# Even mixer's output projection by columns with 512 moving columns; pooled means and the first final norm in fewer vector operations

**Profiler page.** The page is one execution under the profiler, slowest core; times in us unless marked ns, Lnnn a source line. Parts: engine busy times, 40 slices in busy tenths (PEclk is TensorE's granted clock), DMA queues, the critical chain, the costliest instruction groups (busy, mean ns, idle before and its releaser), DMA issues.

```text
span 1209.3 us, 20374 instructions
## 1 busy us (share of the span) xinstructions
PE 1202.2 (99%) x7704; PEld 1077.4 (89%) x7704; DVE 957.1 (79%) x1289; ACT 693.9 (57%) x1018; POOL 68.0 (6%) x92
## 2 busy tenths in 40 slices
PE   9999999999999999999999999999999999999998
PEld 8999888888988998888899998888888889888886
DVE  7897887766788769777568988999757887899943
ACT  7576655544557656555437356666445766566542
POOL 0010000041000000000000100000300100000000
PEclk9999999999999999999999999999999999999999
DMA  8634687756466476765664657775664644777551
GB/s 313 201 112 134 181 244 201 212 177 203 155 194 203 144 199 193 199 179 178 200 201 153 234 140 227 208 198 175 192 200 148 227 140 128 204 208 202 181 199 45
DMA packets 277875, 224.73 MB, mean 186 GB/s; under 512 B 8384, under 2 KB 264656, under 8 KB 277552
## 3 DMA queue, kind: packets, MB, share of 16 engines
q1 hardware_dynamic: 275200, 214.44, 58.6%
q0 software_dynamic: 2032, 8.80, 2.1%
q10 hardware_dynamic: 576, 0.57, 0.1%
HBM read 221.66 MB, written 1.06 MB: 184 GB/s over the span
## 4 chain that ended last, share of the span: by engine, by line
PE 96%; DVE 2%; ACT 1%; issue 1%; POOLq 0%; POOL 0%; DVEq 0%; ACTq 0%
PE ps L2076 37%; PE ps L2082 19%; PE ps L1953 6%; PE ps L1954 6%; PE ps L1955 6%; PE ps L2049 4%; PE ps L2054 2%; PE ps L2292 2%; PE ps L2291 2%; PE ps L2290 2%; PE ps L2204 1%; PE ps L2206 1%; PE ps L2205 1%; PE ps L2329 1%; PE ps L2346 1%; DVE wlo L1130 1%
## 5 line engine op out<-in xcount | busy, mean ns | idle before, releaser
L1130 DVE TENSOR_TENSOR wlo<-raw,whi 128x2048 fp32r<-128x2048 f32 x186 | 422.7, 2275 | 100.5 <-ACT whi L683 100.3
L683 ACT CAST whi<-raw 128x2048 fp32r<-128x2048 f32 (+1 forms) x203 | 382.0, 1883 | 134.4 <-PE ps L1955 49.7
L2076 PE MATMUL ps<-x,whi 128*128 128x512 f32 x1408 | 337.2, 391 | 0.0
L2076 PEld LDWEIGHTS ps<-x,whi 128*128 128x128 f32 x1408 | 258.0, 188 | 49.2
L1953 PE MATMUL ps<-x,whi 128*128 128x256 f32 x672 | 193.9, 289 | 0.2 <-DVE wlo L1130 0.2
L1955 PE MATMUL ps<-x,wlo 128*128 128x256 f32 x672 | 190.0, 283 | 0.0
L1954 PE MATMUL ps<-x,whi 128*128 128x256 f32 x672 | 190.0, 283 | 0.0
L2082 PEld LDWEIGHTS ps<-x,wlo 128*128 128x128 f32 x1408 | 180.8, 191 | 7.4
L2082 PE MATMUL ps<-x,wlo 128*128 128x256 f32 x1408 | 183.2, 283 | 0.0
L1953 PEld LDWEIGHTS ps<-x,whi 128*128 128x128 f32 x672 | 128.6, 191 | 1.7 <-issue 1.0
L1954 PEld LDWEIGHTS ps<-x,whi 128*128 128x128 f32 x672 | 128.7, 192 | 0.2
(11 more groups left out here) (226 smaller groups left out, 1455.6 us busy)
## 6 DMA issues: line engine op xcount, KB each, us to landing
raw<-in_ffn_w_in SPq DMA_DIRECT2D x88, 512.0 KB, 5.0
raw<-in_ffn_w_gate SPq DMA_DIRECT2D x44, 512.0 KB, 4.0
raw<-in_ffn_w_up SPq DMA_DIRECT2D x44, 512.0 KB, 5.3
raw<-in_ffn_w_out SPq DMA_DIRECT2D x38, 512.0 KB, 4.3
raw<-in_ffn_w_down SPq DMA_DIRECT2D x32, 512.0 KB, 4.2
raw<-in_na_w_qkv SPq DMA_DIRECT2D x24, 512.0 KB, 4.7
raw<-in_od_w_in SPq DMA_DIRECT2D x24, 512.0 KB, 4.7
raw<-in_da_w_qkv SPq DMA_DIRECT2D x22, 512.0 KB, 5.9
```

The lines of the kernel that those rows point to most:

```text
L683: nc.scalar.copy(whi[:, c % RING, 0:n], raw[:, c % RING, 0:n]).then_inc(w_hi, 1)
L1130: nc.vector.tensor_tensor(wlo[:, c % RING, 0:n], raw[:, c % RING, 0:n], whi[:, c % RING, 0:n].bitcast(F32), ALU.subtract).then_inc(w_lo, 1)
L2076: return mm(bank(banks[f]), hi[:, k, cols[f]], x[:, k, :, :].rearrange("p a t -> p (a t)"), start=first, stop=end, skip_group_check=opened ...
```

**Old kernel.**

| what | value |
|---|---|
| time, median of 3 runs | 1211.16 us (1210.99 to 1211.26) |
| profiled execution: its time, its span | 1211.13 us, 1209.3 us |
| PE busy | 1202.2 us (99%) |
| DVE busy | 957.1 us (79%) |
| ACT busy | 693.9 us (57%) |
| POOL busy | 68.0 us (6%) |
| PE's share of the chain that ended last | 96% |

**Task.**

```python
x = rmsnorm(h, norm_final)                       # end of the first block
def multiscale_pool(u, pool_w, pool_scale):      # four groups of 128 columns, windows 2, 4, 8, 16
    ...
        cnt = jnp.minimum(pos + 1, w).astype(jnp.float32)[None, :, None]
        groups.append((hi - lo) / cnt - u[..., g * POOL_G:(g + 1) * POOL_G].astype(jnp.float32))
    p = jnp.stack(groups, axis=2).astype(u.dtype)
    y = jnp.einsum('bsgc,gcd->bsgd', p, pool_w).reshape(bsz, s, B_W)
    return y * pool_scale

def even_mixer(h, w_in, conv_w, pool_w, pool_scale, w_out):
    z = h @ w_in
    ...
    y_a = gate_b * causal_dwconv(gate_c * val, conv_w)
    y_b = multiscale_pool(pool_in, pool_w, pool_scale)
    return jnp.concatenate([y_a, y_b], axis=-1) @ w_out

h = h + even_mixer(rmsnorm_2(h, mix_norm_g), ...)
h = h + conv_ffn(rmsnorm_2(h, ffn_norm_g), ...)
```

**Modification.**

`evout` takes its chunks by columns of the weight, 256 output columns each, in the wide form (`half_chunk`): each chunk is done in two halves of its eight row tiles, those fed by the pooled part (tiles 4 to 7) first, in the order chunk 0 and 1 pooled, chunk 0 and 1 convolution, then chunk 2, then chunk 3. Each pair of `h` is updated when its chunk has ended, with two additions, one for either half of its two banks, and its weights' refill is split between the updates. The pooled means take one operation per width, after a correction of the first 16 positions alone. The final norm's scaling by its weights moves from VectorE to ScalarE, ahead of ScalarE's rounding of the convolution's output `ya`; VectorE keeps one multiplication of all of `h` by the row factor. The banks of `ffn2` and `down2` change to those of the other layers.

```diff
@@ -61,7 +61,7 @@
                  (f"proj{layer}", "G", 1), (f"gate{layer}", "F", 4)]
-    plan += [("ev", "F", 8), ("evout", "G", 4), ("ffn2", "F", FT), ("down2", "D", 12),
+    plan += [("ev", "F", 8), ("evout", "F", 4), ("ffn2", "F", FT), ("down2", "D", 12),
              ("v3", "T", 4), ("f3", "F", 1), ("qk3", "F", 8), ("wo3", "G", 4),
@@ -90,7 +90,7 @@
 
-FOURS = [name for name, _, _ in PLAN if name[:2] in ("wo", "v0", "v1", "v3") or name in ("evout", "down3")]
+FOURS = [name for name, _, _ in PLAN if name[:2] in ("wo", "v0", "v1", "v3") or name == "down3"]
 FOURTH = {name: 3 * n for n, name in enumerate(FOURS)}
@@ -138,12 +138,13 @@
 EV_FREE = (0, 0, 0, 0, 1, 2, 3, 5)
-EVOUT_BANKS = (0, 1, 6, 7)
+POOL_BANKS = (0, 1, 6, 7)
+EVOUT_BANKS = ((0, 1), (6, 7), (2, 3), (0, 1))
 F3_BANK = 6
 WIDE = ("ffn0", "ffn1", "ffn2", "ffn3", "down0", "down1", "down2", "down3")
-FFN_BANKS = (((5, 6), (0, 1), (2, 3)), ((5, 6), (0, 1), (2, 3)), ((2, 3), (0, 1), (5, 6)),
+FFN_BANKS = (((5, 6), (0, 1), (2, 3)), ((5, 6), (0, 1), (2, 3)), ((5, 6), (0, 1), (2, 3)),
              ((5, 6), (0, 1), (2, 3)))
-DOWN_BANKS = ((0, 2, 5, 0), (0, 2, 5, 0), (0, 5, 2, 0))
+DOWN_BANKS = ((0, 2, 5, 0),) * 3
 
@@ -197,7 +198,7 @@
             pw = sb("pw", [P, 4, P], F32, c)
-            icnt = sb("icnt", [P, 4, S], F32, c)
+            icnt = sb("icnt", [P, 4, 16], F32, c)
         region = max(2 * FT * S + 3 * RING * S, 16 * S + TT * D + 8 * TT * S + 8 * 384 + S)
@@ -302,6 +303,7 @@
         ya_ok = sem("ya_ok")
+        fin_ok = sem("fin_ok")
         f_part = sem("f_part")
@@ -399,7 +401,7 @@
                 return [r[:, 0:4, :], r[:, 4:8, :]]
-            row = 256 * (EVOUT_ORDER[i] if name in ("evout", "wo3") else i)
+            row = 256 * (WO3_ORDER[i] if name == "wo3" else i)
             r = W[row:row + 256, :].rearrange("(k p) n -> p k n", p=P)
@@ -423,7 +425,7 @@
         EV_ORDER = (6, 7, 2, 3, 4, 5, 0, 1)
-        EVOUT_ORDER = (2, 3, 0, 1)
+        WO3_ORDER = (2, 3, 0, 1)
 
@@ -1064,7 +1066,7 @@
                 for g in range(g0, g0 + 2):
-                    ins = nc.scalar.activation(eb[:, 4 + g, 0, :], bank(EVOUT_BANKS[g])[:, 0:S],
+                    ins = nc.scalar.activation(eb[:, 4 + g, 0, :], bank(POOL_BANKS[g])[:, 0:S],
                                                ACT.Copy, scale=pcol(COL_PSCALE + g))
@@ -1073,12 +1075,14 @@
                     pool_hi(2)
+            for k in range(KT):
+                ins = nc.scalar.activation(h[:, k, :], h[:, k, :], ACT.Copy, scale=gamma("fin1", k))
+            ins.then_inc(fin_ok, 1)
             ac.wait_ge(ya_ok, 1)
             nc.scalar.copy(eb[:, 0:4, 0, :], ya[:]).then_inc(mix_hi, 1)
-            splits("evout", 1)
-            for p in range(4):
-                pair("ffn2", p)
-            split(last("evout") + RING)
+            for i in range(4):
+                split(START["evout"] + i + RING)
+                pair("ffn2", i)
             ffn(2)
@@ -1797,10 +1801,15 @@
                 for g in range(2):
-                    window = pool[:, 1 + g, g:4:2, 16:16 + S]
-                    link(nc.vector.tensor_tensor(window, window, icnt[:, g:4:2, :], ALU.mult))
-                    nc.vector.tensor_tensor(window, window, pool[:, 0, g:4:2, 16:16 + S],
-                                            ALU.subtract).then_inc(pool_ok, 1)
+                    head = pool[:, 1 + g, g:4:2, 16:32]
+                    ins = nc.vector.tensor_tensor(head, head, icnt[:, g:4:2, :], ALU.mult)
+                link(ins)
+                for g in range(4):
+                    window = pool[:, 1 + g % 2, g, 16:16 + S]
+                    ins = nc.vector.scalar_tensor_tensor(
+                        out=window, in0=window, scalar=2.0 ** -(g + 1),
+                        in1=pool[:, 0, g, 16:16 + S], op0=ALU.mult, op1=ALU.subtract)
+                    ins.then_inc(pool_ok, 1)
 
@@ -1819,18 +1828,16 @@
                     ins = nc.vector.scalar_tensor_tensor(
-                        out=eb[:, 4 + g, 1, :], in0=bank(EVOUT_BANKS[g])[:, 0:S],
+                        out=eb[:, 4 + g, 1, :], in0=bank(POOL_BANKS[g])[:, 0:S],
                         scalar=pcol(COL_PSCALE + g), in1=eb[:, 4 + g, 0, :].bitcast(F32),
 
-            def final_first(k0):
-
-                for k in range(k0, k0 + 4):
-                    ins = nc.vector.scalar_tensor_tensor(
-                        out=h[:, k, :], in0=h[:, k, :], scalar=gamma("fin1", k), in1=r1,
-                        op0=ALU.mult, op1=ALU.mult)
-                link(ins)
+            def final_first():
+
+                ve.wait_ge(fin_ok, 1)
+                link(nc.vector.tensor_tensor(h[:], h[:], r1.unsqueeze(1).to_broadcast([P, KT, S]),
+                                             ALU.mult))
 
@@ -1866,11 +1873,24 @@
             split(START["ev"] + 7 + RING)
-            final_first(0)
-            final_first(4)
-
-            splits("evout", 2)
-            updates("evout", EVOUT_BANKS, "ffn2")
+            final_first()
+
+            for p in range(4):
+                b0, b1 = EVOUT_BANKS[p]
+                hp = h[:, 2 * p:2 * p + 2, :]
+                ve.wait_ge(w_used, START["evout"] + p + 1)
+                link(nc.vector.tensor_tensor(hp, ps[:, b0:b1 + 1, 0:S], hp, ALU.add))
+                nc.vector.tensor_tensor(hp, ps[:, b0:b1 + 1, S:2 * S], hp, ALU.add
+                                        ).then_inc(h_ok, 1)
+                lo_x("ffn2", p)
+                if p < 3:
+                    split(START["evout"] + p + RING)
+            for p in range(1, 4):
+                add_square("ffn2", p)
+            fold_squares("ffn2")
+            split(last("evout") + RING)
+            split(last("evout") + 1 + RING)
+            rstd("ffn2")
             ffn(2)
@@ -2104,6 +2124,22 @@
                 ins.then_inc(w_used, 1)
+
+            def half_chunk(banks, c, x, k0, k1, start):
+
+                hi, lo = slot8(whi, c), slot8(wlo, c)
+                pe.wait_ge(w_lo, c + 1)
+                for f in range(2):
+                    for k in range(k0, k1):
+                        mm(bank(banks[f]), hi[:, k, f * P:(f + 1) * P],
+                           x[:, k, :, :].rearrange("p a t -> p (a t)"), start=start and k == k0,
+                           stop=False)
+                for f in range(2):
+                    for k in range(k0, k1):
+                        ins = mm(bank(banks[f])[:, 0:S], lo[:, k, f * P:(f + 1) * P], x[:, k, 0, :],
+                                 start=False, stop=not start and k == k1 - 1)
+                if not start:
+                    ins.then_inc(w_used, 1)
 
@@ -2592,16 +2628,20 @@
                     for g in range(4):
-                        pe.wait_ge(pool_ok, min(g, 1) + 1)
-                        mm(bank(EVOUT_BANKS[g])[:, 0:S], pw[:, g, :],
+                        pe.wait_ge(pool_ok, g + 1)
+                        mm(bank(POOL_BANKS[g])[:, 0:S], pw[:, g, :],
                            pool[:, 1 if g % 2 == 0 else 2, g, 16:16 + S],
             eb = other("mix2")
-            for i in range(3):
-                pe.wait_ge(mix_lo, MIX_BASE["evout"] + (2, 2, 3)[i])
-                for kk in range(2):
-                    g_piece("evout", EVOUT_BANKS, i, kk, eb[:, 2 * EVOUT_ORDER[i] + kk, :, :])
-            g_last("evout", EVOUT_BANKS, [eb[:, 2, :, :], eb[:, 3, :, :]], range(KT))
+            for i, k0 in ((0, 4), (1, 4), (0, 0), (1, 0), (2, 4), (2, 0), (3, 4), (3, 0)):
+                if i < 2 and k0 == 0:
+                    pe.wait_ge(mix_lo, MIX_BASE["evout"] + 3)
+                elif i < 2:
+                    pe.wait_ge(mix_lo, MIX_BASE["evout"] + 2)
+                elif i == 3 and k0 == 4:
+                    pe.wait_ge(h_ok, 4 * (NORM["ffn2"] - 1) + 1)
+                half_chunk(EVOUT_BANKS[i], START["evout"] + i, eb, k0, k0 + 4, k0 == 4)
+            pe.wait_ge(h_ok, 4 * (NORM["ffn2"] - 1) + 2)
             ffn(2)
@@ -2667,8 +2707,8 @@
 
-    inv = np.stack([1.0 / np.minimum(k + 1, wd) for wd in (2, 4, 8, 16)]).astype(np.float32)
-    inv = np.broadcast_to(inv[None], (P, 4, S)).copy()
+    inv = np.stack([wd / np.minimum(k[:16] + 1, wd) for wd in (2, 4, 8, 16)]).astype(np.float32)
+    inv = np.broadcast_to(inv[None], (P, 4, 16)).copy()
     c = np.concatenate([c, dist.astype(np.float32), near.astype(np.float32)], axis=1)
```

**Effect.** The edit hardly moved the run time (+0.25%).

The changed kernel takes 1214.57 us (median of 11 runs, 1213.44 to 1215.19); beside it the kernel before took 1211.30 (1210.99 to 1211.82). The ratio is 1.0025, with a 95% interval from 1.0017 to 1.0033: 3.3 us slower. The forecast was 1213.4, with a range from 1211.2 to 1214.8.

A forecast was written before the change was run, and what follows sets the result against it. TensorE was taken to bound the stretch; its wait for `ya` and VectorE's late queue, against its 0.6 us gain, end the next layer's first chunk at 730.8 instead of 728.50, 2.3 us later: 1213.4 us, likely 1211.2 to 1214.8.

The forecast's parts named there:

- TensorE gains little: Output projection: 192 products of 256 columns take 22.9 us before, 64 of either kind 22.3 after, a gain of 0.6.
- ScalarE's scalings make `ya` late, and TensorE waits 2.0 us: After ScalarE's cast: eight scalings delay rounding `ya`; VectorE's low part ends at 707.5 instead of 705.4, TensorE waits 2.0 us.
- the order by columns is what turns the late `ya` into a wait: Output projection: TensorE has work without `ya` for two half chunks only, 5.6 us, to 705.5.
- VectorE then falls behind: From 707.5 VectorE's queue runs to 730; the next layer's last input tiles come at 729.6 and 730.1, wanted at 728.4.
- the cheaper pooled means lie off the path: VectorE's pooled means: making them cheaper saves nothing on the path, since VectorE waits for ScalarE afterwards anyway.
- 2.3 us reach the end: Next layer's first chunk ends at about 730.8 instead of 728.50; TensorE stays full behind it, so 2.3 us remain.
- The step that failed: TensorE's products: priced throughout at 0.119 us for 256 columns and 0.229 for 512, with no term for the clock.
- the time would stay within 0.2%: Whole kernel: time within 0.2% of before, chance 0.54; slower by over 0.2% had 0.42, faster by over 0.2% 0.04.

**Why the prediction was right, but for one step.**

The main cause: in the changed kernel TensorE waits twice for VectorE in the output projection and the next layer's first chunk, 1.87 us for the low part of `ya`, the convolution's output, and 0.67 us for the last tiles of the next layer's input. On top, and most likely in most runs, its granted clock falls to half behind the first wait. Without both waits the cost is gone: with ScalarE's eight scalings put behind the rounding of `ya`, and one weight chunk's low part put behind the last update of `h`, the kernel took 1211.40 us, ratio 1.0000 to the kernel before (0.9991 to 1.0009), against 1214.57 for the change as made (ratio 1.0025, 1.0017 to 1.0033).

Point by point:

- That TensorE gains little. The prediction had 0.6 us for 64 products of 512 columns and 64 of 256 in place of 192 of 256. Where nothing waits, the projection took 22.5 us instead of 22.9, about half a microsecond less. Right.
- That ScalarE's scalings make `ya` late, and TensorE waits 2.0 us. Right: the eight took 3.30 us ahead of the rounding of `ya`, and TensorE waited 1.87. With the scalings behind the rounding this wait was gone and the kernel took 1211.85.
- That the order by columns is what turns the late `ya` into a wait. The prediction gave TensorE 5.6 us of work without `ya`. Right: by rows it has two whole chunks, and with the same late scalings in the kernel by rows the time was 1211.31, that of before.
- That VectorE then falls behind, with four updates and three low parts in one string. Right: the first chunk of the next layer ended 30.94 us after the end of the input projection, where the forecast had 30.8 and the kernel before 28.52. With `ya` in time and the final norm as before, the rest of the change still cost about 2 us (1213.36).
- That the cheaper pooled means lie off the path. The last six operations on the means replaced four and ended about 1 us earlier, counted from the end of the input projection; VectorE then waited 1.08 us for ScalarE's cast of a weight chunk. The traces bear it out, but no run undid them alone.
- That 2.3 us reach the end, with TensorE full behind the next layer's first chunk. TensorE was full there: from the end of that chunk to the end of the program both kernels took 480.8 us. The stage from the end of the input projection to the end of that chunk was 2.42 us longer in an execution whose clock stayed full: 1.87 and 0.67 us of waits and about 0.4 for the products behind them that start slowly or wait once more, less the half microsecond saved. The step that failed is a term that the sum put at nothing: it priced the products behind a wait like all others, at 0.119 and 0.229 us, and so left out what the clock may lose there. In a kernel that differs from the changed one only in a larger table of corrections, the profile shows the granted clock at 0.50 behind the 1.87 us wait; the next sixteen products took 4.47 us instead of 2.91, the second wait was gone, and the stage took 31.61 us, 0.67 more. That such executions are common is what the mean granted clock points to: 8 of 11 runs of the changed kernel had 0.998 or less, and none of 52 runs of the kernel before. 2.4 and 0.7 are 3.1 of the 3.3 us measured. How much the clock took in the changed kernel itself stays open: its one trace kept the clock full, and its runs with a lower clock (1213.74 to 1215.19) are not set apart from the three others (1213.44 to 1214.85).

The prediction held as likeliest that the time would stay within 0.2%, with 0.54 against 0.42 for slower; the measured time is 0.25% longer, with an interval from 0.17% to 0.33%. The stage's 2.42 us alone are 0.20%, on the border between the two, so the term left out also told there. That the time lies within the stated range owes something to the range's width, since no term of the sum stood for the clock.

The Trainium skill, on its page "TensorE: Matmul & The Clock Gate", in the section "What's actually happening", says that the array has two levels, 2.4 GHz when it has been busy and 1.2 when not, and that the lower one is a throttle which activity releases. The trace of the kernel with the larger table agrees: 1.00 ahead of the 1.87 us wait, 0.50 from 709 to 711, 1.00 again from 713 on. The same page, in the section "Architectural detail: the array is 16× 32×32, not 1× 128×128", says that ScalarE and VectorE take their instructions strictly in order. The changed kernel's trace agrees: VectorE stood idle 3.02 us ahead of `ya`'s low part, although the weight chunk whose low part came next had been cast by 703.11.

**What to carry to other kernels.**

Before work is moved to an engine with idle time, look at what stands behind it in that engine's program: 3.30 us of scalings cost nothing where TensorE had 11.5 us of other work, and 1.9 us of TensorE where a new order of the products had cut that to 5.6. A reordering that gains half a microsecond of TensorE has to keep the slack of the engines that feed it, since every part made between two updates is one that the consumer waits for at the end of the string. And a short wait of TensorE may cost more than its length: behind waits of 1.87 and 1.77 us two traces here show its clock at half.

**What was not expected of the hardware.**

A wait of TensorE of only 1.77 to 1.88 us, after a long stretch almost without gaps, is followed by half the granted clock in some executions and not in others. Four traces have such a wait: behind 1.87 us in the changed kernel with a larger table of corrections and 1.77 us with the final norm put back the clock stood at 0.50, behind 1.87 us in the changed kernel and 1.88 us in the one with a shorter VectorE string (one low part made behind the last update) it stayed at 1.00. In the two traces with a fall, windows of 10 us over the whole execution show no other, but for its last few microseconds. Runs of one program differ in the same way: a mean granted clock of 0.998 or less stood in 8 of 11 runs of the changed kernel and in 6 of 10 of the one with a shorter VectorE string. In the latter the runs with a full clock took 1212.64 to 1213.55 us and the others 1214.47 to 1215.17, a step of about 1.9 us. With the larger table the step was about 0.9 us between the means: there the fall made the second wait go, which gave back part of what it took. Behind a wait of 0.69 us at the end of the stage (the kernel with the scalings behind `ya`) no fall is seen: all 11 runs had 0.999 or 1.000.
